# Decoder trunk with 64 experts: six expert slots, gathers for two steps, 30 steps, five experts fetched beforehand

### What does this kernel compute?

```python
def moe(x, router_w, router_b, w1, w3, w2, ws1, ws3, ws2):
    s = sigmoid(x @ router_w)                       # 256 tokens, 64 experts
    sb = s + router_b
    grp_score = top_k(sb.reshape(N, 8, 8), 2)[0].sum(-1)
    ...                                             # the best 4 of 8 groups
    _, eidx = top_k(where(emask, sb, -inf), 8)      # 8 experts per token
    gates = ...                                     # their s, made to sum to 2.5
    h = silu(einsum("nd,edf->nef", xb, w1)) * einsum("nd,edf->nef", xb, w3)   # D 1024, F 256
    y = einsum("nef,efd->nd", h * gb[..., None], w2)
    shared = (silu(x @ ws1) * (x @ ws3)) @ ws2
    return y + shared

for l in range(2):
    x = layer_norm(alpha * x + mixer(x), ln1_g, ln1_b)
    x = layer_norm(alpha * x + moe(x), ln2_g, ln2_b)
```

### What was edited?

The number of slots goes from 4 to 6. The fifth has its up weights where the norm rows were and its down weights in x; the sixth has its up weights in half of the room of the gathered tokens (`wide`) and its down weights in two new tiles. Small mixer tiles move into the arena's tail, the rows of the second norm are loaded after the last step, and the list of further experts is made in four parts in the router's weights. Gathers are done for two steps at once (`BATCH` 2), the pipeline has 30 steps, and five experts are fixed and fetched beforehand.

```diff
-FIXED = 3
+FIXED = 5
 SEATS = 4
-STEPS = ([[(NE - 3, 2), (NE - 2, 2)], [(NE - 1, 3), (60, 1)]] + [[(i, 3), (58 - i, 1)] for i in range(1, 22)]
-         + [[(i, 2), (58 - i, 2)] for i in range(22, 29)] + [[(0, 4)], [(29, 2), (59, 1), (58, 1)]])
+def expert_steps(count, of_three, of_one, wide_ranks=12, last_two=35):
+    three, two, one = iter(range(1, wide_ranks + 1)), iter(range(wide_ranks + 1, last_two + 1)), iter(range(57, last_two, -1))
+    steps, left = [[(59, 2), (60, 2)], [(61, 2), (62, 2)], [(63, 3), (58, 1)]], wide_ranks
+    for p in range(len(steps), count):
+        if p == of_one:
+            steps.append([(0, SEATS)])
+        elif p in of_three:
+            steps.append([(next(two), 2), (next(one), 1), (next(one), 1)])
+        elif left:
+            steps.append([(next(three), 3), (next(one), 1)])
+            left -= 1
+        else:
+            steps.append([(next(two), 2), (next(two), 2)])
+    return steps
+STEPS = expert_steps(30, (4, 10, 25, 28, 29), 26)
...
-E_SLOTS = 4
+E_SLOTS = 6
+ARENA_SLOTS = 4
-PAIRS = NE // 2
-BATCH = 4
+PAIRS = len(STEPS)
+BATCH = 2
+KS = BANK // (2 * BATCH * CAP)
+AHEAD = BATCH // 2
...
-        xg = wide[:, :, :].rearrange("p i n -> p (i n)").rearrange("p (b k s) -> p b k s", b=2, k=KD)
+        xg = wide[:, 2:4, :].rearrange("p b (k s) -> p b k s", k=KD)
-        passed = norm[0:1, 0:2, :].rearrange("p a b -> p (a b)").rearrange("p (n e) -> p n e", n=MAX_MORE)
+        LIST_PART = MAX_MORE // 4
+        passed = router_w[0:1, :, :]
...
+        up_homes = [arena[:, s * 2 * KD * FE:(s + 1) * 2 * KD * FE] for s in (2, 3, 0, 1)] \
+            + [v.rearrange("p a b -> p (a b)") for v in (norm[:, :, :], wide[:, 0:2, :])]
+        w_up = [home.rearrange("p (w k f) -> p w k f", w=2, k=KD) for home in up_homes]
+        w_down = [[arena[:, first + j * D:first + (j + 1) * D] for j in range(2)]
+                  for first in range(ARENA_SLOTS * 2 * KD * FE, ARENA, KD * FE)] \
+            + [[x[:, j, :] for j in range(2)], [home[:, :] for home in half_slots]]
...
                 load_down(1, 1)
+                load_up(5, 5)
                 turn_done(sp, "out", 3)
                 load_up(2, 2)
                 load_up(3, 3)
                 load_down(2, 2)
+                sp.wait_ge(x1_ready, TT)
+                load_up(4, 4)
                 load_down(3, 3)
+                load_down(5, 5)
                 sp.wait_ge(up_done, TT)
                 sp.wait_ge(order_ready, 1)
                 sp.sem_inc(left_layer, 1)
                 next_up(E_SLOTS)
                 sp.wait_ge(pair_used, 1)
                 next_down(E_SLOTS)
+                sp.wait_ge(x_used, 1)
+                load_down(4, 4)
                 for p in range(PAIRS):
...
+                for i, n in ((2, "ln2_g"), (3, "ln2_b")):
+                    sp.dma_start(norm[:, i, :], a[n][l:l + 1, :].to_broadcast([P, D])).then_inc(norm2_loaded, 16)
...
                 def gather_chunks(i, buf, bank):
-                    for c in range(2):
+                    for c in range(2 * KS):
+                        n = 2 * BATCH * CAP
                         for t in range(TT):
                             for part in range(2):
-                                last = pe.matmul(ps[:, bank + c, :], x_parts[part][:, t, 2 * i + c, :],
+                                last = pe.matmul(ps[:, bank + c // KS, c % KS * n:(c % KS + 1) * n],
+                                                 x_parts[part][:, t, 2 * KS * i + c, :],
                                                  pick[:, buf, t, :, :].rearrange("p a s -> p (a s)"),
                                                  start=(t == 0 and part == 0), stop=(t == TT - 1 and part == 1))
...
                 def pair_step(p, batch, m, has):
-                    if p == 1:
-                        residual(1, 1)
...
                 residual(0, 1)
                 residual(1, 0)
-                pe.wait_ge(xg_dve, 2)
+                residual(1, 1).then_inc(x_used, 1)
+                pe.wait_ge(xg_dve, AHEAD)
```

More of the change, by code:

```diff
@@ L97 @@
 NSEATS = SEATS * PAIRS
-assert len(STEPS) == PAIRS
+KS = BANK // (2 * BATCH * CAP)
+AHEAD = BATCH // 2
+SLOT_LOADS = NE // E_SLOTS + 1
+assert PAIRS % BATCH == 0 and NE % E_SLOTS >= ARENA_SLOTS - 1
 Z0 = 2 * SLOT
 G0 = Z0 + TT * (Z_MG - Z_RQ)
-ARENA = max(G0 + 3 * KD * T, E_SLOTS * EXPERT)
+TAIL = G0 + 3 * KD * T
+ARENA = ARENA_SLOTS * EXPERT
 CHAN_ROWS = TAPS + 3
@@ L178, in build @@
         y_slots = sb("y_slots", [P, 2, BANK], F32R)
+        half_slots = [sb("half_slot0", [P, D])]
         ring = [arena[:, 0:SLOT], arena[:, SLOT:2 * SLOT], third[:, :]]
@@ L203, in build, with tail @@
         ret_p = PT[:, 0:2 * 3 * P].rearrange("p (b c) -> p b c", b=2)
-        chan = sb("chan", [P, KC, CHAN_ROWS])
+        half_slots.append(sb("half_slot1", [P, D]))
+        tail_at = [TAIL]
+        def tail(rows, n):
+            tail_at[0] += n
+            assert tail_at[0] <= ARENA
+            return arena[0:rows, tail_at[0] - n:tail_at[0]]
+        chan = tail(P, KC * CHAN_ROWS).rearrange("p (k r) -> p k r", k=KC)
         chan_raw = E[0:CHAN_ROWS, 1, 0:CH]
         pe_raw = E[0:CB, 1, CH:CH + 2 * DH].rearrange("p (v d) -> p v d", v=2)
-        peT = sb("peT", [DH, 2, CB])
-        w2_kv = sb("w2_kv", [P, 2, 2, DH])
-        hidT = sb("hidT", [P, 2, 2, NG * NCMP])
+        peT = tail(DH, 2 * CB).rearrange("p (v c) -> p v c", v=2)
+        w2_kv = tail(P, 4 * DH).rearrange("p (v h d) -> p v h d", v=2, h=2)
+        hidT = tail(P, 4 * NG * NCMP).rearrange("p (v h n) -> p v h n", v=2, h=2)
         hid = PT[:, 0:CHID]
-        k_cmp = sb("k_cmp", [NG * NCMP, DH])
-        k_cmpT = sb("k_cmpT", [P, NG * NCMP])
-        v_cmp = sb("v_cmp", [NCMP, NG, DH])
+        k_cmp = tail(NG * NCMP, DH)
+        k_cmpT = tail(P, NG * NCMP)
+        v_cmp = tail(NCMP, NG * DH).rearrange("p (g d) -> p g d", g=NG)
         pcT = E[0:NCMP, :, :].rearrange("p i n -> p (i n)").rearrange("p (t h q) -> p t h q", t=TT, h=NH)
-        Ec = sb("Ec", [P, TT, NH, NCMP])
+        Ec = tail(P, TT * NH * NCMP).rearrange("p (t h n) -> p t h n", t=TT, h=NH)
         pos_i = sb("pos_i", [P, TT + 1], I32)
@@ L250, in build @@
         root_ahead = sb("root_ahead", [P, 1])
-        xg = wide[:, :, :].rearrange("p i n -> p (i n)").rearrange("p (b k s) -> p b k s", b=2, k=KD)
+        xg = wide[:, 2:4, :].rearrange("p b (k s) -> p b k s", k=KD)
         hT = PT[:, 0:512].rearrange("p (b j s) -> p b j s", b=2, j=2)
         silu_pair, h_pair = [PT[:, 512 + i * FE:512 + (i + 1) * FE] for i in range(2)]
-        passed = norm[0:1, 0:2, :].rearrange("p a b -> p (a b)").rearrange("p (n e) -> p n e", n=MAX_MORE)
+        LIST_PART = MAX_MORE // 4
+        passed = router_w[0:1, :, :]
+        assert LIST_PART <= KD
         counts = shared_buf[0:1, 0:NE]
@@ L262, in build @@
         listed, order = lists[:, 0:1 + 2 * MAX_MORE], lists[:, 1 + 2 * MAX_MORE:]
-        last_slots = pick[:, 0, :, :, :].rearrange("p t a s -> p (t a s)").rearrange("p (i n) -> p i n", i=2)
+        last_slots = pick[:, :, :, :, :].rearrange("p b t a s -> p (b t a s)").rearrange("p (i n) -> p i n", i=2)
         seatT = nq_buf[0:NE, 1024:1024 + 2 * T]
@@ L361, in build @@
         norm_redone = esem("norm_redone")
+        x_used, norm2_loaded = esem("x_used"), esem("norm2_loaded")
         side_hi, side_ready = esem("side_hi"), esem("side_ready")
@@ L378, in turn_done, with up_loads, down_loads @@
             eng.wait_ge(item_done, NTH[kind, j] + 1)
[L380 to L383, removed]
+        up_homes = [arena[:, s * 2 * KD * FE:(s + 1) * 2 * KD * FE] for s in (2, 3, 0, 1)] \
[4 more added lines that the diff above has]
+            + [[x[:, j, :] for j in range(2)], [home[:, :] for home in half_slots]]
         ret_out = z[:, :, N_RQ:N_RQ + RH * RDV]
[L386 to L391, removed]
         def slot_of(m, b):
-            return (1 + 2 * m + b) % E_SLOTS
+            return 2 * m + b
+        def up_loads(p, m):
+            return 16 * p + (32 * (SLOT_LOADS + 1) - 16 * (PAIRS + m))
+        def down_loads(p, m):
+            return 8 * p + (16 * (SLOT_LOADS + 1) - 8 * (PAIRS + m))
         def pipeline(step, steps=PAIRS + 1):
@@ L405, in down_ready @@
         def down_ready(eng, v):
-            eng.wait_ge(down_loaded[v % E_SLOTS], 16 * (v // E_SLOTS + 1))
+            s = v % E_SLOTS
+            eng.wait_ge(down_loaded[s], (16 if s <= ARENA_SLOTS else 32) * (v // E_SLOTS + 1))
         def rounds_wanted(eng):
@@ L498, in _ @@
                     sp.dma_start(pe_raw[:, i, :], a[f"nsa_pe_{v}"][l]).then_inc(pe_loaded, 16)
-                    sp.dma_start(w2_kv[:, i, :, :], a[f"nsa_w2_{v}"].rearrange("l (h p) d -> l p h d", p=P)[l]) \
-                        .then_inc(w2_loaded, 16)
                 load("ab1")
@@ L505, in _ @@
                 load("nq")
-                sp.wait_ge(x_ready, TT * (l + 1))
-                for i, n in enumerate(("ln1_g", "ln1_b", "ln2_g", "ln2_b")):
```

(74 more changed lines are left out.)

### What did one profiled run look like?

The page is one execution under the profiler, slowest core; times in us unless marked ns, Lnnn a source line. Parts: engine busy times, 40 slices in busy tenths (PEclk is TensorE's granted clock), DMA queues, the critical chain, the costliest instruction groups (busy, mean ns, idle before and its releaser), DMA issues.

```text
span 1839.5 us, 27228 instructions
## 1 busy us (share of the span) xinstructions
PE 1789.9 (97%) x10864; PEld 949.4 (52%) x10865; DVE 638.0 (35%) x1579; ACT 381.8 (21%) x677; POOL 0.3 (0%) x5
## 2 busy tenths in 40 slices
PE   8999999999999999999799999999999999999997
PEld 6555778754444444443375557786544444444432
DVE  5843412164322222222367444112543222222223
ACT  2024511021111111111210244110211111111111
POOL 0000000000000000000000000000000000000000
PEclk9999999999999999999999999999999999999999
DMA  9432353546999999999845232535569999999994
GB/s 315 141 135 96 133 183 138 229 174 257 398 414 410 418 406 415 416 403 416 321 139 183 93 136 92 210 129 211 206 275 402 408 409 414 406 418 409 414 412 172
DMA packets 118758, 522.38 MB, mean 284 GB/s; under 512 B 9252, under 2 KB 27812, under 8 KB 68584
## 3 DMA queue, kind: packets, MB, share of 16 engines
q1 hardware_dynamic: 118632, 520.61, 72.0%
HBM read 519.53 MB, written 1.05 MB: 283 GB/s over the span
## 4 chain that ended last, share of the span: by engine, by line
PE 90%; DVE 4%; DMA 3%; ACT 1%; issue 1%; SPq 1%; DVEq 0%; ACTq 0%
PE ps L1056 23%; PE ps L634 18%; PE ps L642 15%; PE ps L1065 12%; PE ps L1036 7%; PE ps L1101 7%; DMA arena<-in_moe_w_dram 2%; DMA arena<-in_w_in_dram 1%; PE ps L1016 1%; PE ps L982 1%; PE ps L936 1%; PE ps L1082 1%; PE ps L768 1%; PE ps L780 1%; PE ps L792 0%
## 5 line engine op out<-in xcount | busy, mean ns | idle before, releaser
L1056 PE MATMUL ps<-arena,wide 128*32 128x512 f32 x4096 | 451.6, 592 | 0.0
L1056 PEld LDWEIGHTS ps<-arena,wide 128*32 128x32 f32 x4096 | 134.0, 110 | 305.3 <-issue 305.1
L634 PE MATMUL ps<-wide,arena 128*128 128x256 f32 x1152 | 256.6, 383 | 5.3 <-DMA arena<-in_w_in_dram 4.0
L1065 PE MATMUL ps<-arena,PT 128*32 128x512 f32 x2048 | 247.3, 601 | 1.3 <-DMA arena<-in_moe_w_dram 1.3
L634 PEld LDWEIGHTS ps<-wide,arena 128*128 128x128 f32 x1152 | 219.1, 192 | 37.0 <-issue 4.3
L1905 DVE SCALAR_TENSOR_TENSOR y_slots<-ps,slot_gate,y_slots 128x512 fp32r<-128x512 f32 x126 | 94.6, 751 | 270.2 <-ACT y_slots L1392 270.2
L1101 PE MATMUL ps<-y_slots,pickT 128*128 128x512 f32 x504 | 150.3, 420 | 9.3 <-DVE y_slots L1905 9.3
L642 PE MATMUL ps<-arena,wide 128*128 128x512 f32 (+1 forms) x384 | 155.6, 560 | 0.0
L1392 ACT ACTIVATE y_slots<-ps,slot_gate 128x512 fp32r<-128x512 f32 x126 | 86.7, 688 | 323.5 <-PE ps L1065 323.5
L1895 DVE TENSOR_TENSOR PT<-ps,PT 128x256 f32<-128x256 f32 x64 | 27.2, 425 | 348.2 <-ACT PT L1387 348.2
L1101 PEld LDWEIGHTS ps<-y_slots,pickT 128*128 128x128 f32 x504 | 85.7, 190 | 75.9 <-issue 52.0
(11 more groups left out here) (275 smaller groups left out, 1250.2 us busy)
## 6 DMA issues: line engine op xcount, KB each, us to landing
arena<-in_moe_w_dram SPq DMA_DIRECT2D x384, 1024.0 KB, 10.9
arena<-in_w_in_dram SPq DMA_DIRECT2D x16, 2048.0 KB, 8.1
third<-in_w_in_dram SPq DMA_DIRECT2D x12, 2048.0 KB, 8.6
arena<-in_w_in_dram SPq DMA_DIRECT2D x8, 1024.0 KB, 9.1
arena<-in_ret_w_o_dram SPq DMA_DIRECT2D x4, 2048.0 KB, 11.6
arena<-in_shared_w_dram SPq DMA_DIRECT2D x6, 1024.0 KB, 10.4
arena<-in_conv_w_pw_dram SPq DMA_DIRECT2D x2, 2048.0 KB, 8.8
third<-in_nsa_w_k_dram SPq DMA_DIRECT2D x2, 2048.0 KB, 9.7
```

The lines of the kernel that those rows point to most:

```text
L634: last = pe.matmul(out[:, i * T:(i + 1) * T], w[:, k, c * P:(c + 1) * P], act[:, k, :], start=(k == 0), stop=(k == kc - 1))
L1056: last = pe.matmul(ps[i * SEAT:(i + 1) * SEAT, 6, :], xg[:, p // BATCH % 2, k, s:s + SEAT], w13[:, k, :, :], start=(k == 0), stop=(k == KD ...
L1065: last = pe.matmul(ps[rows, bank, :], hT[:, p % 2, j, rows], w_down[v % E_SLOTS][:, j, h * BANK:(h + 1) * BANK], start=(j == 0), stop=(j = ...
```

### What were the times without the change?

| what | value |
|---|---|
| time, median of 3 | 1841.78 us (1835.93 to 1844.99) |
| time of the profiled execution | 1841.39 us |
| its span | 1839.5 us |
| granted TensorE clock | 0.994 |
| PE busy (matmul) | 1789.9 us, 97% |
| PEld busy (weight load) | 949.4 us, 52% |
| DVE busy, ACT busy | 638.0 us, 381.8 us |
| moved by DMA | 522.38 MB, mean 284 GB/s |
| chain that ended last | PE 90%, DVE 4%, DMA 3% |

### What was expected?

The prediction took TensorE to bound the expert stage, with transfers just as full but in time. Per layer 29.3 + 3.3 - 4.2 - 2 = 26.4 us; twice that from 1841.8 gives about 1789 us, range 1773 to 1812 us.

### Faster or slower?

Faster: a run takes 2.4% less time than it did.

| what | before | after |
|---|---|---|
| time, median | 1842.74 us (4 runs) | 1797.87 us (4 runs, 1795.76 to 1800.84) |
| ratio | 1 | 0.9757 (95% interval 0.9741 to 0.9773) |
| time of the profiled execution | 1841.39 us | 1798.22 us |
| its span | 1839.5 us | 1796.4 us |
| granted TensorE clock | 0.994 | 0.993 |

The account below looks back on a forecast made before the run.

Parts of the forecast that it names:

- Two steps fewer: Expert stage, 32 steps become 30 per layer: the two shorter steps at the end vanish, 14.67 us each, 29.3 us less per layer.
- First gather: Start of the expert stage: 32 matmuls in 7.32 us get half the columns, about 4.0 us, 3.3 us less per layer.
- Gathers of 256 columns: Gather steps: 16 matmuls in place of 8, 2.2 us for 2.05, 0.15 us more in 28 steps, 4.2 us per layer.
- Transfers: Expert weights: 442 us against 441 us of steps, six slots even out, three-expert steps near the end may wait: 2 us more per layer.
- The rival of further rounds: Expert stage: 120 seats too few, a further round in both layers, 61 us back, 1850 us; slower by over 0.5%: chance 0.09.

### Why was the prediction right, and where two terms were wrong?

**Main cause of the measured outcome.** The kernel is 44.9 us faster (1842.74 to 1797.87 us) because the expert stage has 30 steps in place of 32 in each of two layers, and TensorE's own work sets the length of most steps. With all else of the change kept and the 32 steps put back (and with them one three-expert step in place of five) the kernel took 1840.54 us: 42.7 of the 44.9 us are gone. The additional slots are the condition of it: with four slots, three experts fetched beforehand and 30 steps it took 1988.21 us, slower than before.

**What bounds the stage.** The forecast said TensorE itself, as it was busy 100.00 of 100 us at 15.31 us per step without a wait. That held for the kernel before. It saw that the transfers were just as full (a DMA share of 1.01) and concluded from TensorE's 100.00 that they arrive in time. That did not carry over to the changed kernel, whose fewer steps must bring the same bytes.

**Two steps fewer, 29.3 us per layer.** Right. The two that vanish were 14.67 us each. In the run with 32 steps put back the two further steps are of the longer kind, with a gather: four of 15.36 us, 61.4 us in both layers, less about 18 us that the waits of the changed kernel had cost, fit the 42.7 us by which it is slower.

**First gather, 3.3 us less per layer.** Right. From its start to the first up products it was 10.10 us before and is 6.81 us after, 3.29 us less.

**Gathers of 256 columns, 4.2 us more per layer.** Too much. The gather of a step went from 2.05 to 2.10 us and the step from 15.31 to 15.36, so 28 steps cost 1.4 us. In the first gather 32 matmuls of 256 columns took 3.83 us, 0.120 us each, so the doubled weight loads hardly show.

**Transfers, 2 us more per layer, near the end.** This is the step that failed, in size and in place. The forecast compared the bytes of the whole stage with its whole length (442 against 441 us) and let six slots even out the rest. In fact TensorE waits for down weights for 14.7 us in both layers together, 1.3 before, and none of these waits is near the end: in the first layer they come at 510.9, 607.3 and 626.3 us, behind the three-expert steps 4 and 10. Such a step takes 9.4 MB, 22.6 us at the 418 GB/s of that stretch, where a step gives 15.4; its three refills of up weights stand in the queue ahead of the down weights that are wanted next (18.42 us from issue to landing, where the median of the expert weights was 10.9 before). Another order in the queue was not run, so its part in the waits is not shown. Behind two of the six waits the clock was at 1.2 GHz for a short time: the next 16 down matmuls took 3.5 to 3.6 us in place of 1.85. Two runs show the cause. With half of each down weight left out of the transfers the waits vanish, the step stays at 15.37 us and the kernel takes 1780.03 us, 17.8 less; its two expert stages are 18.3 us shorter, which is the 14.7 us of waits and 3.6 us of slower clock. With the same five wide steps put side by side at 4 to 8 the waits grow to 42.9 us and the kernel takes 1842.47 us. The kernel before had a small cost of this kind itself, 1.3 us of waits and 1.8 us of slower clock near the end of the second layer (16 down matmuls in 3.39 us and 64 up matmuls in 7.09, in place of 1.85 and 6.87). So the term is (18.3 - 3.1) / 2 = 7.6 us per layer instead of 2.

**The sum.** With the measured terms it is 29.3 + 3.3 - 1.4 - 7.6 = 23.6 us per layer, 47.2 in all, and the two expert stages, from the first gather to the last down products, are 47.2 us shorter (988.1 us before, 940.9 after). The profiled spans differ by less, 43.1 us, and the medians by 44.9: in the profile after, the second layer's mixer, from behind the first 32 matmuls of its input projection to the first gather, takes 3.7 us longer (397.8 in place of 394.2 us), with a wait for its weights of 2.4 us in place of 1.0 and a granted clock of 0.50 just behind it. In the four further runs it took 395.7 to 397.9 us, but the first layer's mixer, too, took 397.4 and 395.6 in two of them and 394.0 in all other profiles; so whether the change causes it stays open, as there is one profile of the kernel before. The forecast had 26.4 per layer and 1789 us, 9 us too low, though its range (1773 to 1812 us) holds the time. That it was not further off is partly luck: the transfers cost 5.6 us per layer more than forecast, the gathers 2.8 us less.

**The rival of further rounds** did not come: 120 seats sufficed, and the bytes moved are the same as before (522.37 and 522.38 MB), where each further round would have fetched two more experts.

**The clock at the launch.** Executions also differ in when the clock rises: the first 32 matmuls of the input projection took 7.14 us in the profiled execution before and 10.07 us in that after. In the second layer it was the other way round, 9.97 us before (at a granted clock of 0.50 over most of it) and 7.14 after. So the two cancel to 0.1 us in the difference of the profiled spans. The Trainium skill ("TensorE: Matmul & The Clock Gate", What you observe) says of such a transition that it varies from run to run, by 0.5 us either way. The trace agrees that it varies, but by more: the first 32 matmuls took 7.14, 7.14, 8.83, 8.83, 8.94 and 10.07 us in six profiles.

### What carries over to other kernels?

Where compute and transfers are both full, fewer and fuller steps gain what the compute loses in steps only if the slots carry the transfers over the steps that need more than a step's time of bytes: compare bytes and time for each stretch between two such steps, not for the whole stage. Place the wide steps apart; the same work in another order was worth 44.6 us here. Count a wait of TensorE higher than its length where it is one of many: the clock added 3.6 us to 14.7 us of waits, and about 20 us to 42.9 us of them.

### What did the runs show of the hardware?

- The transfers reached 418 GB/s over 100 us stretches with TensorE waiting for them, and 413 before. The Trainium skill ("Perfetto Trace Analysis", in the note on HBM above 100%) puts the ceiling of a core whose neighbour is idle at about 435 GB/s, that of its 16 DMA engines. The trace agrees: no run here came above 419 over such a stretch.
- Matmuls of 256 columns in float32r, each with a new weight of 128 columns, ran every 0.120 us (32 of them in 3.83 us; the 16 of a step took 2.10 us). With 512 columns 32 took 7.32 us, and the 8 of a step 2.05 us. The Trainium skill ("TensorE: Matmul & The Clock Gate", LDWEIGHTS) gives the time of a weight load in ns as its columns over 1.2, from which 107 ns is an estimate for 128 columns; the measured spacing is 13 ns above it.
- A short wait can bring the clock to its lower level, but its length alone does not decide it: behind waits of 2.6 and 4.6 us the next 16 down matmuls took 3.52 and 3.61 us in place of 1.85, and behind one of only 0.6 us, in the kernel before, 3.39 us (granted clock 0.54, 0.57 and 0.57), while behind one of 3.5 us the granted clock stayed at 1.00.
